# Layer border of a two-layer streaming encoder: the next layer's first weights loaded, split and used once inside the layer before

## The chip, the cores and the metric

One core of a Trainium2 chip runs the whole kernel as one program. The metric is the device time of one execution in microseconds; several executions are timed and the median is taken.

## What is computed

Two trunk layers of a streaming encoder act on 1,152 rows of 1,024 numbers: 1,024 rows of one new stream and 16 rows of each of eight running streams. Both layers share one shape:

```python
# x: (rows, 1024), float32
m = mixer(x @ w_in)                       # layer 0: latent attention and retention
                                          # layer 1: windowed attention and gated linear attention
x = layer_norm(ALPHA * x + m @ w_out)
f = (silu(conv(x @ w_up_a)) * conv(x @ w_up_b)) @ w_down
x = layer_norm(ALPHA * x + f)
```

The windowed attention of layer 1 projects every row onto two groups of columns, one for each key and value head: 256 columns of queries, 64 of keys, 64 of values and 16 of a gate input that the gated attention uses. One group is a matrix of 1,024 x 400.

## The kernel before, in words

**Tiles and halves.** Rows go in nine tiles of 128: tiles 0 to 7 are the new stream, tile 8 holds the eight running ones. Columns go in eight chunks of 128 (`KD` = 8). A matrix product in float32 quality is made of three products of rounded halves: each operand is split into `hi`, its value rounded to fp32r by ScalarE (ACT), and `lo`, the rest, by a subtraction on GpSimd (POOL) or VectorE (DVE). `mm3` (lines 133 to 137) issues hi x hi, hi x lo and lo x hi for one chunk into one PSUM bank; a tile against 400 columns is 24 matmuls.

**Queues and order.** Each phase is written as one block with a function for each engine, and every engine works through its own list in order. Waits between engines are semaphores, written out by hand. SyncE (SP) issues all the DMAs. A phase ends when every engine has come to the end of its list; then the next block begins.

**End of layer 0** (`phase_trunk`, lines 2012 to 3041). The down projection goes by 11 pairs of weight chunks, with all nine tiles in each pair. The last two pairs are taken tile by tile (`tail_first` and `tail_down`, lines 2448 to 2456): tile t sums into banks 2(t % 3) and 2(t % 3) + 1, first with pair 9 (the odd buffers), then with pair 10 (the even ones). DVE adds the sum to the residual (`tail_add`, line 3015) and takes mean and variance (`fnorm.stats`), ACT takes the root (line 1971). For tiles 0 to 6 ACT normalises and POOL multiplies by the gain and adds the bias (lines 2004 and 2009); for tiles 7 and 8 DVE does this in two passes, `centre` (line 1988) and `finish` (line 1994). SP stores each normalised tile for layer 1 (line 2262).

Layer 1 wants the rows transposed and split. So four tiles behind the adds, PE transposes tile t with eight small matmuls (`f_t`, line 2445), ACT rounds the transposed tile (`f_hi`, line 2728) and DVE subtracts (`f_lo`, line 3019). `f_t(4)` comes right behind the last down matmuls and `f_t(5)` to `f_t(8)` after it:

```python
f_banks = lambda t: 0 if t in (4, 6, 8) else 6                    # 2092
                if t == 4:                                         # 2440, in f_t
                    pe.wait_ge(ad, ADDED + 7)
                elif t:
                    pe.wait_ge(fxlo, t if t < 4 else t - 1)
```

Two bank pairs serve the transposes of tiles 4 to 8 (banks 0 and 1, and 6 and 7), and a transpose waits until `f_lo` of an earlier tile has emptied its pair.

**Start of layer 1** (`phase_swa`, lines 1403 to 1938). The windowed attention projects the tiles in the order 8, 0, 1, ... 7 for the first group, then again for the second; the n-th projection writes bank n % 2. SP first issues the loads of the first group's eight weight chunks (`Split.load`, line 112, a ring of four places, so the last four wait for subtractions), then nine loads of constants; ACT rounds each chunk (line 117), POOL and DVE subtract the even and the odd ones (lines 126 and 1823), and PE's projections wait chunk by chunk. The constants end with `wa` (line 1479); ahead of the last three SP waits until POOL has cleared two buffers (lines 1511 and 1513), and DVE waits for all of the constants before it does anything with a projection (line 1910). ACT copies a projection's values (line 1722), DVE rotates queries and keys (lines 1835 to 1839), PE transposes them (line 1559), and scores follow:

```python
                elif s < TILES:                                    # 1685, PE's loop over slots
                    project(s, range(KD - 2 if shared(s) else KD))
                if 1 <= s <= TILES:
                    transposes(s - 1)
```

The second group's weights are loaded into the ring behind the constants and split while the last tile of the first group is projected.

Of the kernel before, what the change touches and what calls it, by code (L numbers as in the profile page):

```python
# [91 lines left out]
class Split:  # L92

    def __init__(self, c, name, n, width, src, ring=4, base=None):
        self.c, self.n, self.width, self.src, self.ring = c, n, width, src, ring
        self.size = 4 * width * (ring + 2 * n)
        if base is None:
            base = (c.nc.sbuf_base + 31) // 32 * 32  # L100
            c.sb(name + "_place", [P, (base - c.nc.sbuf_base + self.size) // 4])
        self.raw = c.nc.alloc_sbuf_tensor_at(name + "_raw", [P, ring, width], F, offset=base)
        self.hi = c.nc.alloc_sbuf_tensor_at(name + "_hi", [P, n, width], R, offset=base + 4 * width * ring)
        self.lo = c.nc.alloc_sbuf_tensor_at(name + "_lo", [P, n, width], R, offset=base + 4 * width * (ring + n))
# [1297 lines left out]

def phase_swa(c, G):

# [5 lines left out]
    W = 400  # L1410
    w = Split(c, "swaw", KD, W, lambda i, k: A["w_swa"][i, k])
    qk = c.sb("swa_qk", [P, 3, 320])
# [4 lines left out]
    PTs = c.sb("swa_pT", [P, 2, 8, P])  # L1417
    cK = c.sb("swa_cachekT", [HD + 8, NB * P])
    cV = c.sb("swa_cachev", [P, NB, HD])
    tab = c.sb("swa_tab", [P, NT, 32])  # L1420
    ta = c.sb("swa_ta", [P, 5, 16])
# [44 lines left out]
    with nc.Block() as block:  # L1466
        @block.sync
        def _(sp):
            w.load(sp, 0)
            sp.dma_start(tab[:], A["swa_tab"]).then_inc(cl, 16)  # L1470
# [10 lines left out]
            sp.dma_start(cV[:], A["c_swa_v"][0]).then_inc(cvl, 16)  # L1481
            w.load(sp, 1)
            for n in ("k", "v"):
# [23 lines left out]
        @block.gpsimd  # L1507
        def _(pool):
            w.free_slots(pool)
            G.w.free_slots(pool)  # L1510
            nc.gpsimd.memset(gaT, 1.0).then_inc(on, 1)
            pool.wait_ge(on, 1)
            nc.gpsimd.memset(Pb[:], 0.0).then_inc(on, 1)
            w.make_lo(pool, nc.gpsimd, 0, 0)

            def keep(n):
                i, t = where(n)
                pool.wait_ge(qkr, n + 1)
# [5 lines left out]
            w.make_lo(pool, nc.gpsimd, 0, 1)  # L1524
            for n in (8, 9, 17):
                keep(n)
            G.w.make_lo(pool, nc.gpsimd, 0, 0)

        @block.tensor
        def _(pe):  # L1530
            def project(n, ks):
# [172 lines left out]
        def _(act):  # L1704
            def make_hi(i, ks):
                for k in ks:
                    if i:
                        if k < KD - 1:
                            act.wait_ge(cu, k + 1)
                        else:  # L1710
                            act.wait_ge(prj, NT)
                    w.make_hi(act, i, (k,))

# [36 lines left out]
            def step(m, rest=None):  # L1750
# [4 lines left out]
                if rest is not None:  # L1755
                    keep_v(rest)
                    if rest == TP:
                        make_hi(1, range(4, KD))
                if m < UNITS:
# [26 lines left out]
            act.wait_ge(on, 1)  # L1786
            make_hi(0, range(KD))
            for s in range(SLOTS):
# [5 lines left out]
                if s == TP:  # L1794
                    make_hi(1, range(4))
                if s < TILES and not shared(s):
# [19 lines left out]
        def _(dve):  # L1816
# [66 lines left out]
            def step(m, n=None, rest=None):  # L1883
# [4 lines left out]
                if rest is not None:  # L1888
                    rotate(rest)
                    if rest == TP:  # L1890
                        make_lo(1, (5, 7))
                if n is not None:
# [15 lines left out]

            make_lo(0, range(1, KD, 2))
            dve.wait_ge(cl, 112)  # L1910
            link(nc.vector.tensor_scalar(nsk[:], sk[:], -1.0, None, ALU.mult))
            for s in range(SLOTS):
# [3 lines left out]
                if s == TP:  # L1916
                    make_lo(1, (1, 3))
                if s < TILES and not shared(s):
# [92 lines left out]

def phase_trunk(c, block, layer, m, L):

# [77 lines left out]
    tail_pair = lambda t: t % 3  # L2091
    f_banks = lambda t: 0 if t in (4, 6, 8) else 6
    F_BEHIND = 4
# [79 lines left out]
    if True:  # L2173
        @block.sync
        def _(sp):
# [91 lines left out]
        def _(pool):  # L2267
# [84 lines left out]
            for t in range(NT - len(WHOLE)):  # L2352
                fnorm.scale(pool, t)
                if not by_dve(t):
                    fnorm.add_bias(pool, nc.gpsimd, t)

        @block.tensor
        def _(pe):
# [95 lines left out]
            def tail_first(t):  # L2454
                pe.wait_ge(ad, ADDED - 4 + 2 * t if t < 3 else ADDED + t - 2)
                tail_down(t, 1, True)

# [57 lines left out]
            for t in range(NT):  # L2515
                if t >= 2 and t + 1 < NT:
                    tail_first(t + 1)
                tail_down(t, 0, False).then_inc(dm, 1)
                if more and t >= F_BEHIND:
                    f_t(t - F_BEHIND)  # L2520
            if more:
                for t in range(NT - F_BEHIND, NT):
                    f_t(t)

        @block.scalar
        def _(act):
# [203 lines left out]
            for t in range(NT):  # L2730
# [316 lines left out]
def build(nc, A, mask_columns, stages=99):  # L3047
# [17 lines left out]
    with nc.cleanup_on_exit():  # L3065
# [16 lines left out]
        if stages > 2:  # L3082
            run(phase_mla_sample, M, W)
    with nc.cleanup_on_exit():
        c.sb("ret_pad", [P, max(aligned() - nc.sbuf_base, 4) // 4])
        X = MixWeights(c, 0, aligned())
        with nc.Block() as block:
            phase_trunk(c, block, 0, X, phase_linear(c, block, True, X, W))
    with nc.cleanup_on_exit():
# [8 lines left out]
        G.prj = c.sem("gla_projected")  # L3098
        run(phase_swa, G)
        X = MixWeights(c, 1, base)  # L3100
        with nc.Block() as block:
            phase_trunk(c, block, 1, X, phase_linear(c, block, False, X, G))

# [180 lines left out]
```

## Time and profile before

| | us |
|---|---|
| median of 3 runs | 2951.3 (2948.19 to 2952.25) |
| the profiled execution | 2951.78 |
| its span | 2949.8 |
| PE busy | 2816.7 (95%) |
| PE weight loads busy | 2494.7 (85%) |
| DVE busy | 1958.4 (66%) |
| ACT busy | 1101.1 (37%) |
| POOL busy | 1071.7 (36%) |

PE is TensorE's matmuls. Times in the trace count from the span's start. The granted clock is the share of TensorE's full clock of 2.4 GHz that it was given; 0.50 is the lower level, 1.2 GHz. In a line of the timeline the square bracket is the idle time ahead of an instruction and what ended it; matmuls are pipelined, so a start-to-start distance tells more than a length. Idle time of an engine that nothing waits for costs nothing.

### The profile page before, as it was taken

The page shows a single profiled execution, that of the slowest core. Times are in us where ns is not written, and L with a number is a line of the kernel's source. Part 1 is how long each engine was busy: PE and PEld are TensorE (multiplying, and loading weights), DVE is VectorE, ACT ScalarE, POOL GpSimd, SP SyncE. Part 2 cuts the span into 40 slices and gives each one's busy share as a digit, 9 for nine tenths or more (in the row PEclk, how much of TensorE's full clock was granted, in tenths as well). Part 3 has the DMA queues.
Part 4 walks back from the last instruction along what each step waited for, and adds up shares of the span by engine and source line. Part 5 has one row for each costly group of instructions (what it writes and reads, how often), then busy time and mean ns, then how long its engine had stood idle before and what let it go on. Part 6 is the DMA issues. An engine that isn't in the chain of part 4 may idle for free. (4 is left out here: it accounts for less than half of the span.)

```text
span 2949.8 us, 47456 instructions
## 1 busy us (share of the span) xinstructions
PE 2816.7 (95%) x16927; PEld 2494.7 (85%) x16927; DVE 1958.4 (66%) x3412; ACT 1101.1 (37%) x2112; POOL 1071.7 (36%) x854
## 2 busy tenths in 40 slices
PE   8899799998999999999998898998999999999997
PEld 7455578887899999998887798997899999998886
DVE  3466654566578888888556464455568888888556
ACT  5334542334353334332113464334344334332112
POOL 1244421112136666652225101122137666652224
PEclk9999899999999999999999998999999999999999
DMA  3100350113212212124222111113212112124222
GB/s 117 51 8 13 122 186 23 37 40 111 86 65 82 75 67 80 69 89 176 91 91 96 52 37 42 30 45 115 86 65 81 69 73 81 67 91 176 91 91 102
DMA packets 90615, 233.61 MB, mean 79 GB/s; under 512 B 21514, under 2 KB 35996, under 8 KB 89429
## 3 DMA queue, kind: packets, MB, share of 16 engines
q1 hardware_dynamic: 90484, 231.85, 22.6%
q8 instruction: 84, 1.38, 0.2%
q14 instruction: 47, 0.38, 0.0%
HBM read 181.97 MB, written 50.50 MB: 79 GB/s over the span
## 5 line engine op out<-in xcount | busy, mean ns | idle before, releaser
L135 PE MATMUL psum<-xT_hi,tk_w 128*128 128x320 f32 (+1 forms) x1536 | 453.7, 295 | 2.8 <-ACT tk_u L2560 2.8
L137 PE MATMUL psum<-xT_hi,tk_w 128*128 128x320 f32 (+1 forms) x1536 | 453.8, 295 | 0.0
L136 PE MATMUL psum<-xT_lo,tk_w 128*128 128x320 f32 (+1 forms) x1536 | 452.6, 295 | 0.0
L2297 POOL TENSOR_TENSOR tk_w<-tk_sums,tk_w 128x512 fp32r<-128x512 f32 x160 | 307.0, 1938 | 170.2 <-ACT tk_w L2580 170.2
L135 PEld LDWEIGHTS psum<-xT_hi,tk_w 128*128 128x128 f32 x1536 | 289.5, 188 | 3.1 <-issue 3.1
L136 PEld LDWEIGHTS psum<-xT_lo,tk_w 128*128 128x128 f32 x1536 | 289.7, 189 | 0.0
L137 PEld LDWEIGHTS psum<-xT_hi,tk_w 128*128 128x128 f32 x1536 | 289.0, 188 | 0.0
L135 PE MATMUL psum<-tk_t,tk_w 128*128 128x256 f32 x960 | 284.5, 296 | 3.2 <-POOL tk_w L2297 3.2
L137 PE MATMUL psum<-tk_t,tk_w 128*128 128x256 f32 x960 | 284.5, 296 | 0.0
L136 PE MATMUL psum<-tk_t,tk_w 128*128 128x256 f32 x960 | 283.7, 296 | 0.0
L2973 DVE TENSOR_TENSOR x_or_mix<-x_or_mix,psum 128x512 f32<-128x512 f32 x288 | 195.3, 686 | 130.0 <-PE psum L137 129.6
L2858 DVE TENSOR_TENSOR tk_u<-tk_u,psum 128x256 f32<-128x256 f32 (+1 forms) x600 | 184.2, 347 | 65.5 <-PE psum L137 64.5
L2297 POOL TENSOR_TENSOR tk_w<-tk_wraw,tk_w 128x512 fp32r<-128x512 f32 x120 | 183.0, 1539 | 80.0 <-ACT tk_w L2580 80.0
L2821 DVE SCALAR_TENSOR_TENSOR tk_c<-tk_u,tk_cw,tk_c 128x1168 f32<-128x1168 f32 x88 | 168.9, 1919 | 25.9 <-ACT tk_c L2589 25.6
L135 PEld LDWEIGHTS psum<-tk_t,tk_w 128*128 128x128 f32 x960 | 181.9, 189 | 3.8 <-POOL tk_w L2297 3.8
L2589 ACT ACTIVATE tk_c<-tk_u,tk_cw 128x1168 f32<-128x1168 f32 x88 | 120.0, 1366 | 169.8 <-DVE tk_u L2858 169.7
L136 PEld LDWEIGHTS psum<-tk_t,tk_w 128*128 128x128 f32 x960 | 182.1, 190 | 0.0
L137 PEld LDWEIGHTS psum<-tk_t,tk_w 128*128 128x128 f32 x960 | 181.5, 189 | 0.0
L607 POOL TENSOR_SCALAR mla_p<-mla_p,mla_ri 128x128 f32<-128x128 f32 (+7 forms) x64 | 110.1, 1723 | 194.0 <-DVE mla_ri L636 194.0
L135 PE MATMUL psum<-tk_d_even,tk_g_even 128*128 128x512 f32 x432 | 169.8, 393 | 7.2 <-DVE tk_g_even L2965 3.4
L2580 ACT ACTIVATE tk_w<-tk_sums 128x512 fp32r<-128x512 f32 x160 | 99.8, 628 | 203.5 <-PE psum L137 158.6
L136 PE MATMUL psum<-tk_d_even,tk_g_even 128*128 128x512 f32 x432 | 168.9, 391 | 0.0
(460 smaller groups left out, 7069.6 us busy)
## 6 DMA issues: line engine op xcount, KB each, us to landing
tk_wraw<-in_w_up SPq DMA_DIRECT2D x88, 512.0 KB, 4.2
ates_between_projections<-tk_g SPq DMA_DIRECT2D x44, 576.0 KB, 2.8
tk_graw<-ates_between_projections SPq DMA_DIRECT2D x44, 576.0 KB, 6.3
tk_draw<-in_w_down SPq DMA_DIRECT2D x44, 512.0 KB, 5.4
x_between_sublayers<-x_or_mix SPq DMA_DIRECT2D x18, 512.0 KB, 2.6
tk_resid<-x_between_sublayers SPq DMA_DIRECT2D x18, 512.0 KB, 7.5
s_ckv<-in_c_ckv SPq DMA_DIRECT2D x8, 1024.0 KB, 6.3
retw_raw<-in_w_ret SPq DMA_DIRECT2D x32, 256.0 KB, 3.4
```

The lines of the kernel that those rows point to most:

```text
L135: nc.tensor.matmul(out, a[0], b[0], start=first, stop=False)
L136: nc.tensor.matmul(out, a[0], b[1], start=False, stop=False)
L137: return nc.tensor.matmul(out, a[1], b[0], start=False, stop=last)
L607: nc.gpsimd.tensor_scalar(p, p, ri[:, u % 4:u % 4 + 1], None, ALU.mult).then_inc(scl, 1)
L2297: nc.gpsimd.tensor_tensor(W7[:, i, 1], src, W7[:, i, 0].bitcast(F), ALU.subtract).then_inc(wl, 1)
L2580: nc.scalar.activation(W7[:, i, 0], src, ACT.Copy).then_inc(wh, 1)
L2589: nc.scalar.activation(cv[:, ab, 2:], u[:, ab, 2:], ACT.Identity, bias=cw[:, ab, col4(j, 3)], scale=cw[:, ab, col4(j, 2)]).then_inc(c0, 1)
L2821: nc.vector.scalar_tensor_tensor(cv[:, ab, 2:], u[:, ab, 1:UW - 1], cw[:, ab, col4(j, 1)], cv[:, ab, 2:], ALU.mult, ALU.add).then_inc(cch, 1)
L2858: return nc.vector.tensor_tensor(out, x, view(PS[:, (2 * i + p) % 7, :]), ALU.add)
L2973: nc.vector.tensor_tensor(x, x, PS[:, n % 6, :], ALU.add).then_inc(ad, 1)
```

## The change

The first group's weights of layer 1 are loaded and split in layer 0's tail instead of at the start of layer 1, into memory that the tail has finished with. SP issues the eight loads behind the last pair's subtractions. The raw chunks go where the last pair's raw chunks lay; the halves go over the buffers of pair 9, so ACT waits for the last `tail_first` (semaphore `N.free`) before it rounds. ACT rounds four chunks behind the root of tile 7 and four behind that of tile 8; POOL makes all eight subtractions behind its last bias add. PE projects tile 0 (the second in layer 1's order) into bank 1, chunks 0 to 3 between `f_t(5)` and `f_t(6)`, and 4 to 7 between `f_t(6)` and `f_t(7)`. Tiles 4, 6 and 7 are transposed into banks 2, 4 and 2 in place of 0, 0 and 6, tile 8 into 6 in place of 0. In layer 1 the first load, split and the projection of tile 0 are gone; the second group's weights use the ring as the first did, and three constants lie at new addresses.

```diff
@@ Split.__init__: the halves can lie apart from the ring
-    def __init__(self, c, name, n, width, src, ring=4, base=None):
+    def __init__(self, c, name, n, width, src, ring=4, base=None, halves=None):
...
+        halves = base + 4 * width * ring if halves is None else halves
@@ phase_swa
-    w = Split(c, "swaw", KD, W, lambda i, k: A["w_swa"][i, k])
+    w = N.w
...
         def _(sp):
-            w.load(sp, 0)
             sp.dma_start(tab[:], A["swa_tab"]).then_inc(cl, 16)
...
-            w.load(sp, 1)
+            w.load(sp, 0)
...
             nc.gpsimd.memset(Pb[:], 0.0).then_inc(on, 1)
-            w.make_lo(pool, nc.gpsimd, 0, 0)
...
-                    if n % NT == 0:
-                        w.wait(pe, k, i)
+                    if n == NT:
+                        w.wait(pe, k)
...
-                    last.then_inc(prj, 1)
+                    last.then_inc(prj, 2 if n == 0 else 1)
...
-                elif s < TILES:
+                elif s < TILES and s != 1:
                     project(s, range(KD - 2 if shared(s) else KD))
...
-            make_hi(0, range(KD))
...
-            make_lo(0, range(1, KD, 2))
@@ phase_trunk
-    f_banks = lambda t: 0 if t in (4, 6, 8) else 6
+    f_banks = lambda t: {4: 2, 6: 4, 7: 2}.get(t, 6)
+    if more:
+        assert m.base == N.start, (m.base, N.start)
+        nraw = (m.at(tag + "next_raw0", 78848, [P, 5, 400]), m.at(tag + "next_raw1", 92160, [P, 3, 400]))
+    next_raw_of = lambda k: nraw[k // 5][:, k % 5, :]
...
             sp.dma_start(fb[:], A["ln_ffn_b"][layer].partition_broadcast(P)).then_inc(fgl, 16)
+            if more:
+                sp.wait_ge(dlv, 2 * PAIRS)
+                for k in range(KD):
+                    sp.dma_start(next_raw_of(k), A["w_swa"][0, k]).then_inc(N.ld, 16)
             for t in range(NT):
                 sp.wait_ge(*normed(t))
                 sp.dma_start(dst[t], XM[:, t, :]).then_inc(ys, 16)
...
                     fnorm.add_bias(pool, nc.gpsimd, t)
+            if more:
+                for k in range(KD):
+                    pool.wait_ge(N.hi, k + 1)
+                    nc.gpsimd.tensor_tensor(N.w.lo[:, k, :], next_raw_of(k), N.w.hi[:, k, :].bitcast(F), ALU.subtract).then_inc(N.lo, 1)
...
-                if t == 4:
-                    pe.wait_ge(ad, ADDED + 7)
+                if t in (4, 6):
+                    pe.wait_ge(ad, ADDED + 6 + t // 2)
                 elif t:
-                    pe.wait_ge(fxlo, t if t < 4 else t - 1)
+                    pe.wait_ge(fxlo, {5: 4, 7: 5, 8: 6}.get(t, t))
...
+            def project_next(ks):
+                for k in ks:
+                    pe.wait_ge(N.lo, k + 1)
+                    mm3(nc, PS[:, 1, 0:400], (xTh[:, k, 0:P], xTl[:, k, 0:P]), (N.w.hi[:, k, :], N.w.lo[:, k, :]), k == 0, k == KD - 1)
...
-                    tail_first(t + 1)
+                    first = tail_first(t + 1)
+                    if more and t + 2 == NT:
+                        first.then_inc(N.free, 1)
...
             if more:
-                for t in range(NT - F_BEHIND, NT):
-                    f_t(t)
+                f_t(5)
+                project_next(range(4))
+                f_t(6)
+                project_next(range(4, KD))
+                f_t(7)
+                f_t(8)
...
                 fnorm.root(act, t)
                 if t not in WHOLE:
                     fnorm.normalise(act, t)
+                elif more:
+                    if t == WHOLE[0]:
+                        act.wait_ge(N.free, 1)
+                        act.wait_ge(N.ld, 16 * KD)
+                    for k in range(4) if t == WHOLE[0] else range(4, KD):
+                        nc.scalar.activation(N.w.hi[:, k, :], next_raw_of(k), ACT.Copy).then_inc(N.hi, 1)
```

## Rows read from the trace of the kernel before

**Rows 1.** Windows: stretch, length, busy PE, PEld, DVE, ACT, POOL, clock, DMA, GB/s

```profile
1561.00:1563.60 2.60, 0.50 (x3) 0.10 (x2) 2.46 (x1) 1.06 (x2) 1.24 (x1) 1.00 0.11 32
...
1564.40:1567.60 3.20, 3.20 (x9) 2.53 (x8) 0.00 (x0) 0.00 (x0) 0.00 (x0) 0.50 0.13 44
...
1612.00:1628.00 16.00, 6.60 (x32) 5.50 (x32) 13.29 (x15) 4.27 (x5) 0.00 (x0) 0.68 0.22 88
1628.00:1648.00 20.00, 12.15 (x56) 11.38 (x57) 6.58 (x14) 7.13 (x15) 7.71 (x8) 0.74 0.61 168
...
1668.00:1700.00 32.00, 32.00 (x212) 29.68 (x211) 17.95 (x54) 17.47 (x63) 0.00 (x0) 1.00 0.00 1
```

**Rows 2.** Timeline of PE at the border: start, length, line, operation, idle before

```profile
1620.02 1.94 PE L2445 MATMUL psum<-ident,x_or_mix 128*128 128x128 f32 x8 [5.72 <-DVE xT_lo L3019]
1622.55 3.60 PE L2445 MATMUL psum<-ident,x_or_mix 128*128 128x128 f32 x16 [0.58 <-DVE xT_lo L3019]
1635.51 0.70 PE L135 MATMUL psum<-swaw_hi,xT_hi 128*128 128x400 f32 x1 [9.37 <-POOL swaw_lo L126]
...
1639.67 0.45 PE L135 MATMUL psum<-swaw_hi,xT_hi 128*128 128x400 f32 x1
...
1642.58 0.34 PE L135 MATMUL psum<-swaw_hi,xT_hi 128*128 128x400 f32 x1
...
1646.96 0.38 PE L1559 MATMUL psum<-ident,swa_qk 128*128 128x128 f32 x2
```

**Rows 3.** Timeline of SP's DMA issues, end of layer 0 and start of layer 1

```profile
1578.33 43.28 SPq L2262 DMA_DIRECT2D x_between_layers<-x_or_mix  x9
1629.93 7.68 SPq L112 DMA_DIRECT2D swaw_raw<-in_w_swa  x8
...
1640.12 0.29 SPq L1477 DMA_DIRECT2D swa_p<-in_swa_q_rows  x1
...
1641.08 0.24 SPq L1479 DMA_DIRECT2D swa_w_a<-in_w_a2b  x1
```

**Rows 4.** Timeline of ACT, the same stretch

```profile
1609.25 0.29 ACT L1971 ACTIVATE tk_f_mv<-tk_f_mv,tk_f_eps 128x1 f32<-128x1 f32 x1 [0.97 <-DVEq L1964]
1610.89 1.02 ACT L2728 ACTIVATE xT_hi<-psum 128x1024 fp32r<-128x1024 f32 x1 [1.35 <-PE psum L2445]
1617.27 0.30 ACT L1971 ACTIVATE tk_f_mv<-tk_f_mv,tk_f_eps 128x1 f32<-128x1 f32 x1 [5.35 <-DVEq L1964]
...
1633.81 2.05 ACT L117 ACTIVATE swaw_hi<-swaw_raw 128x400 fp32r<-128x400 f32 x4 [6.61 <-DMA swaw_raw<-in_w_swa]
```

**Rows 5.** Timeline of DVE, the same stretch

```profile
1596.57 1.23 DVE L3019 TENSOR_TENSOR xT_lo<-psum,xT_hi 128x1024 fp32r<-128x1024 f32 x1
...
1609.32 2.52 DVE L1988 SCALAR_TENSOR_TENSOR x_or_mix<-x_or_mix,tk_f_mv,tk_ffn_gain 128x1024 f32<-128x1024 f32 x1 [0.16 <-DVE tk_f_mv L1963]
...
1614.40 1.21 DVE L3015 TENSOR_TENSOR x_or_mix<-x_or_mix,psum 128x1024 f32<-128x1024 f32 x1
...
1617.33 1.28 DVE L1988 SCALAR_TENSOR_TENSOR x_or_mix<-x_or_mix,tk_f_mv,tk_ffn_gain 128x1024 f32<-128x1024 f32 x1 [0.15 <-DVE tk_f_mv L1963]
...
1627.23 1.22 DVE L3019 TENSOR_TENSOR xT_lo<-psum,xT_hi 128x1024 fp32r<-128x1024 f32 x1 [0.43 <-ACT xT_hi L2728]
...
1645.13 0.17 DVE L1911 TENSOR_SCALAR swa_negsink<-swa_sink 128x10 f32<-128x10 f32 x1 [3.38 <-DMA swa_w_a<-in_w_a2b]
```

**Rows 6.** Timeline of POOL, the same stretch

```profile
1595.64 2.41 POOL L2009 TENSOR_TENSOR x_or_mix<-x_or_mix,tk_ffn_bias 128x1024 f32<-128x1024 f32 x1
...
1608.37 2.39 POOL L2009 TENSOR_TENSOR x_or_mix<-x_or_mix,tk_ffn_bias 128x1024 f32<-128x1024 f32 x1
...
1631.35 1.81 POOL L1513 MEMSET swa_p<- 128x2048 f32 x1
...
1638.58 1.04 POOL L126 TENSOR_TENSOR swaw_lo<-swaw_raw,swaw_hi 128x400 fp32r<-128x400 f32 x1 [1.79 <-ACT swaw_hi L117]
```

**Rows 7.** DMA issues of 1540 to 1680: KB each, median us to landing

```profile
x_between_layers<-x_or_mix SPq DMA_DIRECT2D x9, 512.0 KB, 2.6
```

More of the change, by code:

```diff
@@ L102, in __init__ @@
         self.raw = c.nc.alloc_sbuf_tensor_at(name + "_raw", [P, ring, width], F, offset=base)
-        self.hi = c.nc.alloc_sbuf_tensor_at(name + "_hi", [P, n, width], R, offset=base + 4 * width * ring)
-        self.lo = c.nc.alloc_sbuf_tensor_at(name + "_lo", [P, n, width], R, offset=base + 4 * width * (ring + n))
+        halves = base + 4 * width * ring if halves is None else halves
+        self.hi = c.nc.alloc_sbuf_tensor_at(name + "_hi", [P, n, width], R, offset=halves)
+        self.lo = c.nc.alloc_sbuf_tensor_at(name + "_lo", [P, n, width], R, offset=halves + 4 * width * n)
         self.ld = [c.sem(f"{name}_loaded{s}") for s in range(ring)]
@@ L1400, in phase_linear, with phase_swa @@
     return out
-def phase_swa(c, G):
+def phase_swa(c, G, N):
     nc, A, PS = c.nc, c.A, c.PS
     W = 400
-    w = Split(c, "swaw", KD, W, lambda i, k: A["w_swa"][i, k])
+    w = N.w
+    early = N.start + 18944 + 6400
+    assert nc.sbuf_base <= early - 6400
+    tab = nc.alloc_sbuf_tensor_at("swa_tab", [P, NT, 32], F, offset=early)
+    cK = nc.alloc_sbuf_tensor_at("swa_cachekT", [HD + 8, NB * P], F, offset=early + 1152)
+    cV = nc.alloc_sbuf_tensor_at("swa_cachev", [P, NB, HD], F, offset=early + 1152 + 4096)
+    c.sb("swa_skip", [P, (N.start + 32768 + 25600 - nc.sbuf_base) // 4])
     qk = c.sb("swa_qk", [P, 3, 320])
@@ L1417, in phase_swa @@
     PTs = c.sb("swa_pT", [P, 2, 8, P])
-    cK = c.sb("swa_cachekT", [HD + 8, NB * P])
-    cV = c.sb("swa_cachev", [P, NB, HD])
-    tab = c.sb("swa_tab", [P, NT, 32])
     ta = c.sb("swa_ta", [P, 5, 16])
@@ L1523, in _ @@
             keep(0)
-            w.make_lo(pool, nc.gpsimd, 0, 1)
+            w.make_lo(pool, nc.gpsimd, 0, 0)
             for n in (8, 9, 17):
@@ L1704, in _, with make_hi @@
         def _(act):
-            def make_hi(i, ks):
+            def make_hi(ks):
                 for k in ks:
[L1707 to L1712, printed above, removed]
+                    if k < KD - 1:
+                        act.wait_ge(cu, k + 1)
+                    else:
+                        act.wait_ge(prj, NT)
+                    w.make_hi(act, 0, (k,))
             def keep_v(n):
@@ L1757, in step @@
                     if rest == TP:
-                        make_hi(1, range(4, KD))
+                        make_hi(range(4, KD))
                 if m < UNITS:
@@ L1794, in _ @@
                 if s == TP:
-                    make_hi(1, range(4))
+                    make_hi(range(4))
                 if s < TILES and not shared(s):
@@ L1890, in step @@
                     if rest == TP:
-                        make_lo(1, (5, 7))
+                        make_lo(0, (5, 7))
                 if n is not None:
@@ L1916, in _ @@
                 if s == TP:
-                    make_lo(1, (1, 3))
+                    make_lo(0, (1, 3))
                 if s < TILES and not shared(s):
@@ L2009, in add_bias, with phase_trunk @@
         ops.tensor_tensor(x, x, self.bias, ALU.add).then_inc(done or self.xr, 1)
-def phase_trunk(c, block, layer, m, L):
+def phase_trunk(c, block, layer, m, L, N):
     nc, A, PS = c.nc, c.A, c.PS
@@ L2455, in tail_first @@
                 pe.wait_ge(ad, ADDED - 4 + 2 * t if t < 3 else ADDED + t - 2)
-                tail_down(t, 1, True)
+                return tail_down(t, 1, True)
+            def project_next(ks):
+                for k in ks:
+                    pe.wait_ge(N.lo, k + 1)
+                    mm3(nc, PS[:, 1, 0:400], (xTh[:, k, 0:P], xTl[:, k, 0:P]), (N.w.hi[:, k, :], N.w.lo[:, k, :]), k == 0, k == KD - 1)
             mix_t(0)
@@ L3083, in build @@
             run(phase_mla_sample, M, W)
+    N = Bag()
+    N.start = aligned() + 32
+    N.w = Split(c, "swaw", KD, 400, lambda i, k: A["w_swa"][1, k], base=N.start + 18944, halves=N.start + 32768)
+    N.ld, N.hi, N.lo, N.free = (c.sem("swaw_first_" + n) for n in ("loaded", "hi", "lo", "place_free"))
     with nc.cleanup_on_exit():
@@ L3087, in build @@
         with nc.Block() as block:
-            phase_trunk(c, block, 0, X, phase_linear(c, block, True, X, W))
+            phase_trunk(c, block, 0, X, phase_linear(c, block, True, X, W), N)
     with nc.cleanup_on_exit():
@@ L3098, in build @@
         G.prj = c.sem("gla_projected")
-        run(phase_swa, G)
+        run(phase_swa, G, N)
         X = MixWeights(c, 1, base)
         with nc.Block() as block:
-            phase_trunk(c, block, 1, X, phase_linear(c, block, False, X, G))
+            phase_trunk(c, block, 1, X, phase_linear(c, block, False, X, G), None)
 def rope_angles(pos, dim, theta):
```

## Prediction

> **What bounds the kernel now.** The page comes first. PE is busy 2816.7 of 2949.8 us, and in the chain that ended last nearly all named time is PE's, so only a stretch where PE stands idle can give time back. The stretches by window show one at the layer border: PE works 32.00 of 32 us inside the attention of layer 1, but 6.60 of 16 us at the end of layer 0's down projection and 12.15 of 20 us across the border, where the granted clock is 0.68 and 0.74 instead of 1.00 [rows 1]. PE's timeline says what ends each pause: layer 0's late transposes wait for `f_lo` (5.72 us ahead of `f_t(6)`), then 9.37 us pass until the first weights of layer 1 are split [rows 2]. In that second wait stand a barrier, a load, a rounding and a subtraction: SP issues the first load at 1629.93 (B from here on), ACT rounds at 1633.81, PE starts at 1635.51 [rows 2 to 4]. The first transposes of layer 1, from which its old order of work runs on unchanged, start at 1646.96, which is B + 17.03.
>
> **Loads.** Eight loads of 200 KB move to SP's queue, behind the wait for the last pair's subtractions and ahead of the nine stores of layer 0, the first of which goes at 1578.33 [rows 3]. PE's own wait for those subtractions ends at 1563.6 [rows 1]. The same eight issues, with waits in between, took 7.68 us at the border [rows 3], so they are out by 1571.3, 7 us before that store. ACT needs them at 1609.5, and 38 us of down matmuls lie between: cost 0. Were that cover gone, the 7.68 us would delay stores, whose last lands unwaited for. The second half's loads keep their place behind the constants, and their readers still come nine tiles later: 0. New addresses and bank pairs issue nothing.
>
> **Rounding on ACT.** Eight copies of 0.51 us (2.05 for four) [rows 4]. Four follow `root(7)`, from 1609.54 to 1611.6, and push `f_hi(4)` back from 1610.89; its reader `f_lo(4)` comes on DVE behind `centre(8)`, which ends at 1618.61 [rows 4, 5], so that costs 0. Four follow `root(8)`, from 1617.57 to 1619.6; `f_hi(5)`, which stood there, then ends at 1620.6, while DVE comes to `f_lo(5)` only after `f_lo(4)` (1.22) and `finish(8)` (1.28 like `centre(8)`), at about 1621.2: 0 again, with 0.6 us of cover. Past that, `f_lo(5)` to `f_lo(8)` and the border slip one for one.
>
> **Subtractions on POOL.** Eight of 1.04 us, free to start when POOL's last bias add ends at 1610.76 [rows 6]. They meet `centre` and `finish` of tiles 7 and 8 on DVE. The rows price a meeting: `centre(7)` beside that bias add takes 2.52 us, `centre(8)` with POOL idle 1.28, while `f_lo`, which reads PSUM, takes 1.23 beside a bias add and 1.22 alone [rows 5, 6]. So DVE's instructions with both inputs in SBUF wait for POOL's, by anything from 0 to 1.04 us; I take 0.6 for `finish(7)` and again for `finish(8)`, and the subtractions wait as long for the DVE instruction that they meet. The first four end at about 1616.7. The eighth ends at 1622.3 if nothing collides (from 1618.1, four of 1.04), and at 1624.5 with `root(8)` 0.6 late and about 1.6 of one `centre` and one `finish` in the way.
>
> `centre(7)` ended at 1611.84, 1.08 us after the bias add's end, though alone it takes 1.28 [rows 5, 6]: the two overlap by 0.2. The Trainium skill (SBUF — State Buffer, section "SBUF: two separate sides") says that a VectorE instruction with two SBUF inputs and a GpSimd instruction that reads SBUF exclude each other for the whole instruction. The wait agrees with it, the 0.2 us do not; by the rule alone three meetings would cost 0.6 us more and the sum below would be 2945.1.
>
> **PE at the end of layer 0.** `f_t(6)` no longer waits for `f_lo(4)` (until 1620.02) but for tail add 8, which ended at 1615.61 [rows 2, 5] and now ends at 1616.2, and for twelve new matmuls queued ahead of it. The 3 us gained end in a new wait: the other twelve stand ahead of `f_t(7)` and `f_t(8)` and need POOL's eighth subtraction. What follows that sets the end: three matmuls (0.55 us at 0.18 apart, 1.0 at 0.33), sixteen transposes (3.60 us at the clock of then, 1.8 at twice that) [rows 2], and the last `f_hi` and `f_lo`, which end at 1628.45, 2.30 us after the last transposes [rows 2, 5]. From 1622.3 or 1624.5 that gives 1627.0, 1629.2, 1629.2 or 1631.4 against 1628.45: from -1.4 to +3.0 us. I take **+1.2**, a little above the middle, since the rows show the collision and the low clock both.
>
> **The border.** After it PE has split weights at once, and only tile 8 is left to project. The old 24 matmuls that started cold ran twelve from 1635.51 to 1639.67 (0.33 us apart), and the 24 of tile 0 took 1642.58 to 1646.96 (0.18 apart) [rows 2]. I price the new ones alike: B + 0.3 + 4.16 + 2.2 + 0.2 for the last to drain, B + 6.9. A value copy and a rotation, together about 1.4, bring the transposes to B + 8.3: a gain of 8.7. But the constants come into sight. SP waits for POOL's memsets (1631.35 + 1.81, B + 3.23), then issues two row loads and last `wa`, 0.96 us after the first of them: B + 4.2 [rows 3, 6]. How soon it lands bounds DVE. The old `wa` was issued at 1641.08 and released DVE at 1645.13, 4.05 us later [rows 3, 5]; a store of layer 0 took 2.6 [rows 7]. At 2.6 the projection still ends last, gain 8.7; at 4.05 DVE starts at B + 8.25, transposes at B + 9.6, gain 7.4. I take **8.0**, the middle, as less traffic stands ahead of it than in the old row. The last unknown is the clock. PE now pauses 1.5 to 2.8 us before those transposes; after a pause of 2.10 us at 1561 the granted clock was 0.50 for 3.2 us [rows 1]. A repeat costs nine matmuls 0.15 us each, 1.4 us; none costs 0, which the forecast takes.
>
> **Sum.** +1.2 - 8.0 = -6.8 us. The profiled execution took 2951.78 us (span 2949.8 and 2.0 around it), so it would take 2944.98; it stands 0.5 above the median of the three runs (2951.3), so the forecast is **2944.5 us**. What a measurement of this kernel can tell from no change is about 0.2%, 5.9 us.
>
> **The rivals.**
> Late tail: collisions and low clock both, tail +3.0, and a gain of 7.5: -4.5, 2946.8. For it: the clock of 0.68 in the old tail [rows 1]. Against it: PE has more to do there now.
> Constants take the place of the weights: gain 7.4, less 1.4 for the clock, tail +1.2: -4.8, 2946.5. The change would then not do what it says, since the early projection of tile 0 had covered that landing. For it: the 4.05 us [rows 3, 5]; against it: eight big loads stood ahead of it then.
> Clock stays up through the border: tail -1.0, gain 8.5: -9.5, 2941.8. Against it: some 4 us without matmuls at the barrier, and the clock after the 2.10 us [rows 1].
> The other side: every DVE instruction holds POOL off, not only those with two SBUF inputs. Then each of the last four subtractions waits about 1.25 us: from 1618.7, 4 x 2.29 gives 1627.9, and with 6.9 us of matmuls, transposes and copies 1634.8, or +6.4. Two such waits among the first four make `root(8)` 2.5 later, so +8.9, and against 8.0 the kernel is 0.9 slower, 2952.2. It decides from a tail 8.0 us longer on. Against it stands `f_lo` at 1.23 us beside POOL [rows 5, 6].
>
> **How the numbers follow.** Forecast 0.55, late tail 0.17, constants 0.14, clock up 0.09, other side 0.05. The forecast's own spread is its two unknowns, -5.0 to -8.5; three quarters of it lie past 5.9 us, 0.41, with 0.09 of the clock case and 0.03 from the two middle cases: faster 0.53. Most of the other side is within 0.2%, so slower 0.04 and same 0.43. The range 2941.0 to 2949.0 holds the first four cases with 1 to 2 us for the spread of the runs (2948.19 to 2952.25), and leaves out the rest.
>
> **What would show it.** Right: the last `f_lo` of layer 0 ends about 1 us later than 1628.45, PE's first matmul of layer 1 stands under 0.5 us behind the new phase's first DMA issue, the transposes 8 to 9 us behind it instead of 17.03, and POOL's eighth subtraction ends near 1624. Wrong: subtractions that end past 1626, DVE released by `wa` later than B + 8.3, or matmuls 0.33 us apart after the first transposes of layer 1. A difference outside 1560 to 1665 would belong to no step here.

## The result and the profile after

| | us | executions |
|---|---|---|
| kernel before, median (lowest to highest) | 2948.45 (2945.14 to 2952.25) | 8 |
| changed kernel, median (lowest to highest) | 2939.89 (2936.18 to 2943.24) | 8 |
| changed kernel, the profiled execution | 2937.73, span 2935.9 | 1 |

The ratio is 0.9974, with an interval of 0.9965 to 0.9984: faster by 4.7 to 10.3 us. The sum of the prediction, -6.8 us, lies inside that; the time of 2939.89 us lies 1.1 us below the range's lower end. The changed kernel's page, its first lines (busy time, share of the span, instructions):

```profile
span 2935.9 us, 47457 instructions
PE 2810.2 (96%) x16927; PEld 2491.0 (85%) x16927; DVE 1955.7 (67%) x3408; ACT 1100.3 (37%) x2112; POOL 1081.8 (37%) x858
```

The span is 13.9 us shorter than that of the profiled execution before. Only part of it belongs to the change. Matching instructions of the two traces by name and shape shows where the shift grows: 4.0 us stand before the tail of layer 0 begins and 1.6 us at its first pauses, both in code that the change leaves alone; 6.2 us between the start of `f_t(3)` and the first transposes of layer 1, where the change lies; 2.1 us behind that, again in code left alone. The windows of the changed kernel (columns as in [rows 1]):

```profile
180.00:200.00 20.00, 17.40 (x100) 10.43 (x100) 11.93 (x29) 9.16 (x25) 11.30 (x7) 1.00 0.06 19
1552.00:1570.00 18.00, 16.45 (x73) 13.34 (x72) 10.22 (x14) 6.49 (x8) 6.86 (x3) 1.00 0.48 160
1616.00:1626.00 10.00, 5.12 (x23) 4.33 (x22) 5.04 (x5) 2.05 (x2) 2.22 (x2) 0.80 0.13 52
1626.27:1632.10 5.83, 5.80 (x17) 5.76 (x18) 0.00 (x0) 0.00 (x0) 2.86 (x2) 0.50 0.27 64
1632.00:1642.00 10.00, 8.42 (x48) 7.62 (x47) 3.47 (x14) 6.30 (x16) 0.41 (x2) 0.99 0.42 136
...
1780.00:1830.00 50.00, 41.88 (x288) 39.60 (x289) 16.83 (x44) 19.57 (x53) 7.19 (x9) 0.90 0.17 50
```

The same first two stretches of the kernel before:

```profile
180.00:200.00 20.00, 17.68 (x72) 10.37 (x72) 9.39 (x23) 6.98 (x21) 10.12 (x6) 0.74 0.02 7
1552.00:1570.00 18.00, 15.90 (x63) 12.68 (x63) 7.21 (x6) 5.72 (x6) 5.05 (x2) 0.91 0.37 140
```

In 180 to 200 us both kernels run the same program, and the granted clock was 0.74 in one execution and 1.00 in the other; in the same 20 us PE got through 72 matmuls and through 100. The shift between the two grows by 4.0 us there; about 0.9 us lost before it and as much gained behind it cancel. In 1552 to 1570 the old execution lost its clock for 3.2 us behind a pause of 2.10 us [rows 1]; in the new one the pause was 1.6 us and the clock stayed at 1.00. That is the 1.6 us. The early loads fall into that stretch, but they are not the reason: `banks` below, which has none, kept 1.00 there too, behind a pause of 1.30 us.

Now the change itself. PE's timeline of the changed kernel (start, length, line, operation, idle time ahead and what ended it); L2456 are the `f_t`, L136 to L138 are `mm3`, L1561 the first transposes of layer 1:

```profile
1600.57 1.03 PE L2456 MATMUL psum<-ident,x_or_mix 128*128 128x128 f32 x8
...
1607.65 1.30 PE L2456 MATMUL psum<-ident,x_or_mix 128*128 128x128 f32 x8 [2.40 <-DVE xT_lo L3047]
1608.61 0.68 PE L136 MATMUL psum<-swaw_hi,xT_hi 128*128 128x400 f32 x1
...
1612.31 1.03 PE L2456 MATMUL psum<-ident,x_or_mix 128*128 128x128 f32 x8
1614.30 0.45 PE L136 MATMUL psum<-swaw_hi,xT_hi 128*128 128x400 f32 x1 [0.95 <-POOL swaw_lo L2366]
...
1617.27 0.45 PE L136 MATMUL psum<-swaw_hi,xT_hi 128*128 128x400 f32 x1 [1.16 <-POOL swaw_lo L2366]
...
1618.27 0.46 PE L136 MATMUL psum<-swaw_hi,xT_hi 128*128 128x400 f32 x1 [0.19 <-POOL swaw_lo L2366]
...
1619.19 3.28 PE L2456 MATMUL psum<-ident,x_or_mix 128*128 128x128 f32 x16
1626.30 0.67 PE L136 MATMUL psum<-swaw_hi,xT_hi 128*128 128x400 f32 x1 [3.83 <-PEq L3116]
...
1632.11 0.41 PE L138 MATMUL psum<-swaw_hi,xT_lo 128*128 128x400 f32 x1
...
1633.26 0.34 PE L138 MATMUL psum<-swaw_hi,xT_lo 128*128 128x400 f32 x1
1635.15 0.44 PE L1561 MATMUL psum<-ident,swa_qk 128*128 128x128 f32 x2 [1.55 <-DVE swa_qk L1839]
```

Three things are to be seen. `f_t(6)` waits for nothing any more (1612.31), where it had waited 5.72 us [rows 2]. The second half of the early projection waits chunk by chunk for POOL, and the sixteen transposes of `f_t(7)` and `f_t(8)` stand behind it, though their rows are normalised and their banks are free (by `f_lo(4)` at 1614.61 and `f_lo(5)` at about 1617.4). They run 3.28 us, close to the 3.60 us of [rows 2], at a granted clock of 0.57. And the 9.37 us ahead of the first projection in [rows 2] have become 3.83, which the barrier ends.

POOL's timeline of the changed kernel, the eight subtractions:

```profile
1605.13 5.98 POOL L2366 TENSOR_TENSOR swaw_lo<-tk_next_raw,swaw_hi 128x400 fp32r<-128x400 f32 x4
1612.81 5.41 POOL L2366 TENSOR_TENSOR swaw_lo<-tk_next_raw,swaw_hi 128x400 fp32r<-128x400 f32 x4 [1.70 <-ACT swaw_hi L2763]
```

DVE's timeline of the same kernel; L1993 is `finish`, L3047 `f_lo`, L1910 the first instruction that waits for the constants:

```profile
1607.61 1.60 DVE L1993 SCALAR_TENSOR_TENSOR x_or_mix<-x_or_mix,tk_f_mv,tk_ffn_bias 128x1024 f32<-128x1024 f32 x1
...
1614.71 1.62 DVE L1993 SCALAR_TENSOR_TENSOR x_or_mix<-x_or_mix,tk_f_mv,tk_ffn_bias 128x1024 f32<-128x1024 f32 x1
1616.25 2.34 DVE L3047 TENSOR_TENSOR xT_lo<-psum,xT_hi 128x1024 fp32r<-128x1024 f32 x2
1622.19 2.60 DVE L3047 TENSOR_TENSOR xT_lo<-psum,xT_hi 128x1024 fp32r<-128x1024 f32 x2 [3.60 <-ACT xT_hi L2750]
1633.26 0.17 DVE L1910 TENSOR_SCALAR swa_negsink<-swa_sink 128x10 f32<-128x10 f32 x1 [8.47 <-DMA swa_w_a<-in_w_a2b]
1634.05 0.41 DVE L1835 COPY swa_qk<-psum 128x240 f32<-128x240 f32 x1 [0.62 <-ACT swa_v L1723]
```

SP's DMA issues in the same kernel, the loads of the weights (the first of the eight lies ahead of this view), the stores, and the constants of layer 1:

```profile
1559.87 3.28 SPq L2266 DMA_DIRECT2D tk_next_raw<-in_w_swa  x7
1572.71 43.96 SPq L2269 DMA_DIRECT2D x_between_layers<-x_or_mix  x9
1626.27 0.33 SPq L1473 DMA_DIRECT2D swa_tab<-in_swa_tab  x1
...
1630.46 0.24 SPq L1482 DMA_DIRECT2D swa_w_a<-in_w_a2b  x1
```

The loads are out 9.6 us before the first store, against 7 foreseen. POOL's groups of four take 5.98 and 5.41 us where four alone would take 4.16 [rows 6]: they meet DVE, as expected. The last `f_lo` ends at 1624.79, counted from `f_t(3)` 1.94 us later than before. The border is B = 1626.27. `wa` is issued at B + 4.19 and lets DVE go 2.80 us later, and DVE then still idles 0.62 us for the copy of the projection's values: the constants do not set the end here, the projection does.

### The profile page after: what moved, and what is told of

Same layout as the page of the kernel before. It is cut to its first block and busy times, and to the rows that moved or that the text cites. A ratio compares the mean times of both kernels' runs of the same rounds, so it can differ in the third digit from the quotient of the medians.

```text
span 2935.9 us, 47457 instructions
## 1 busy us (share of the span) xinstructions
PE 2810.2 (96%) x16927; PEld 2491.0 (85%) x16927; DVE 1955.7 (67%) x3408; ACT 1100.3 (37%) x2112; POOL 1081.8 (37%) x858
## 5 line engine op out<-in xcount | busy, mean ns | idle before, releaser
L136 PE MATMUL psum<-xT_hi,tk_w 128*128 128x320 f32 (+1 forms) x1536 | 453.6, 295 | 2.8 <-ACT tk_u L2582 2.8
L138 PE MATMUL psum<-xT_hi,tk_w 128*128 128x320 f32 (+1 forms) x1536 | 453.7, 295 | 0.0
L136 PEld LDWEIGHTS psum<-xT_hi,tk_w 128*128 128x128 f32 x1536 | 289.4, 188 | 3.1 <-issue 3.1
L138 PEld LDWEIGHTS psum<-xT_hi,tk_w 128*128 128x128 f32 x1536 | 288.9, 188 | 0.0
L136 PE MATMUL psum<-tk_t,tk_w 128*128 128x256 f32 x960 | 284.4, 296 | 3.3 <-POOL tk_w L2304 3.3
L138 PE MATMUL psum<-tk_t,tk_w 128*128 128x256 f32 x960 | 284.4, 296 | 0.0
L2304 POOL TENSOR_TENSOR tk_w<-tk_wraw,tk_w 128x512 fp32r<-128x512 f32 x120 | 183.1, 1540 | 80.1 <-ACT tk_w L2602 80.1
L136 PEld LDWEIGHTS psum<-tk_t,tk_w 128*128 128x128 f32 x960 | 181.9, 189 | 3.9 <-POOL tk_w L2304 3.9
L138 PEld LDWEIGHTS psum<-tk_t,tk_w 128*128 128x128 f32 x960 | 181.4, 189 | 0.0
L136 PE MATMUL psum<-tk_d_even,tk_g_even 128*128 128x512 f32 x432 | 168.8, 391 | 5.9 <-DVE tk_g_even L2993 3.1
```

Of the source, the lines that this page charges most:

```text
L136: nc.tensor.matmul(out, a[0], b[0], start=first, stop=False)
L138: return nc.tensor.matmul(out, a[1], b[0], start=False, stop=last)
L2304: nc.gpsimd.tensor_tensor(W7[:, i, 1], src, W7[:, i, 0].bitcast(F), ALU.subtract).then_inc(wl, 1)
```

## The experiments

All times below count from the start of `f_t(3)` (1600.57 in the changed kernel's trace, 1606.17 before), since what precedes it differs between executions of one kernel. B is the first DMA issue of layer 1, "DVE free" the end of its wait for `wa`, "transposes" the first of layer 1. The ratios are to the kernel before on the same chip, with their interval; the first four experiments ran on one chip (kernel before: median 2947.62, 2940.49 to 2956.11 in 31 executions), and the last four on another (2946.93, 2939.83 to 2953.64 in 24).

| kernel | last `f_lo` | B | DVE free | transposes | median us | ratio |
|---|---|---|---|---|---|---|
| before | 22.28 | 23.76 | 38.96 | 40.79 | | |
| changed | 24.22 | 25.70 | 32.69 | 34.58 | 2939.89 | 0.9974 (0.9965 to 0.9984) |
| again | 24.23 | 25.70 | 33.04 | 34.64 | 2944.01 | 0.9987 (0.9975 to 0.9998) |
| banks | 20.65 | 22.12 | 37.58 | 39.29 | 2945.74 | 0.9992 (0.9982 to 1.0001) |
| noproj | 21.28 | 22.75 | 29.84 | 34.11 | 2939.70 | 0.9978 (0.9968 to 0.9988) |
| order | 20.41 | 21.88 | 28.65 | 29.96 | 2938.86 | 0.9973 (0.9960 to 0.9985) |
| order2 | 20.40 | 21.87 | 29.55 | 30.86 | 2938.84 | 0.9970 (0.9958 to 0.9982) |
| order_wa | 20.42 | 21.89 | 28.09 | 29.40 | 2938.46 | 0.9970 (0.9958 to 0.9982) |
| order_warm | 20.40 | 22.07 | 28.93 | 30.24 | 2941.77 | 0.9981 (0.9970 to 0.9992) |
| order_wa_warm | 20.41 | 22.10 | 28.52 | 29.82 | 2939.92 | 0.9974 (0.9964 to 0.9984) |

**again: the changed kernel once more, unaltered.** It asks how much of the 13.9 us comes back.

> The changed kernel unchanged, timed anew against the kernel before. Theory A (the change is worth the 6 to 7 us that the border shows; the rest of the 8.6 us between the medians is the spread of executions): from the start of f_t(3) the last f_lo of layer 0 ends after 24 us and the first transposes of layer 1 start after 34.6 us (before: 22.3 and 40.8), each within 1.5 us; ratio 0.9975, within 0.9965 to 0.9985. The code ahead of the tail is the same in both, and its time differs by several us from one execution to the next. Rival B (the change gives more than the border shows, through something later or earlier): the code ahead of the tail takes the same time in every execution within 1 us, and the ratio stays at 0.997 or below.

Measured: 2944.01 us in the middle of 12 executions (2938.05 to 2948.68), 4.1 us above the first eight of the same program. From `f_t(3)` to the transposes the two traces agree within 0.06 us. What differs lies ahead: the down tail's first add stood at 1562.63 us in the first trace and at 1566.92 in this one. The windows of this execution show it:

```profile
180.00:200.00 20.00, 17.41 (x71) 10.23 (x72) 9.27 (x23) 7.58 (x21) 9.51 (x6) 0.74 0.03 8
1552.00:1570.00 18.00, 16.70 (x74) 13.53 (x73) 8.51 (x9) 5.97 (x7) 5.07 (x2) 1.00 0.69 238
```

The clock of 0.74 near 190 us is back in the same program, and the shift between the two traces grows by 3.96 us between 175 and 200 us. So those 4 us are no effect of the change. Nor are the 2.1 us behind the transposes: from the start of `f_t(3)` to the transposes this execution gains 6.15 us on the kernel before, and behind them it loses 0.25. The expected ratio ended at 0.9985 and 0.9987 came out, a miss by 0.0002 with an interval that overlaps.

**banks: the kernel before with the three bank pairs alone.**

```diff
-    f_banks = lambda t: 0 if t in (4, 6, 8) else 6
+    f_banks = lambda t: {4: 2, 6: 4, 7: 2}.get(t, 6)
...
-                if t == 4:
-                    pe.wait_ge(ad, ADDED + 7)
+                if t in (4, 6):
+                    pe.wait_ge(ad, ADDED + 6 + t // 2)
                 elif t:
-                    pe.wait_ge(fxlo, t if t < 4 else t - 1)
+                    pe.wait_ge(fxlo, {5: 4, 7: 5, 8: 6}.get(t, t))
```

> The kernel before with the three bank pairs alone (banks and waits of the transposes as changed, no early weights). Theory A: f_t(6) starts at about 9.7 us after f_t(3) begins instead of 13.85, f_t(8) 1.8 us sooner than before, last f_lo at 20.5 instead of 22.3; first transposes of layer 1 at 39 instead of 40.8; ratio 0.9994. Rival E (f_lo on DVE follows its own list and sets the end, so banks give nothing): last f_lo at 22.3 within 0.5, ratio 1.000.

Measured: the last `f_lo` 1.63 us earlier than before, the transposes 1.50. PE's timeline of this kernel:

```profile
1609.52 1.94 PE L2445 MATMUL psum<-ident,x_or_mix 128*128 128x128 f32 x8 [1.46 <-DVE x_or_mix L3015]
...
1616.31 1.94 PE L2445 MATMUL psum<-ident,x_or_mix 128*128 128x128 f32 x8 [0.58 <-DVE xT_lo L3019]
1627.82 0.70 PE L135 MATMUL psum<-swaw_hi,xT_hi 128*128 128x400 f32 x1 [9.58 <-POOL swaw_lo L126]
```

`f_t(6)` waits 1.46 us for the tail's add in place of 5.72 for `f_lo` [rows 2], and the old 9.58 us for the split weights stay. So the banks are worth 1.5 us of the 6.2, and in the changed kernel the tail is slower for all that: something gives back 3.6 us (24.22 against 20.65).

**order: the early projection moved behind the transposes that it held up.**

```diff
                 f_t(6)
-                project_next(range(4, KD))
                 f_t(7)
+                project_next(range(4, 6))
                 f_t(8)
+                project_next(range(6, KD))
```

> The changed kernel with PE's last list reordered: f_t(7) directly behind f_t(6), and f_t(8) between new matmuls 4 to 5 and 6 to 7. Theory A (the tail grew by 1.9 us because f_t(7) and f_t(8) stand behind the twelve matmuls that wait for POOL's last subtractions): the last f_lo ends 3.5 us earlier than in the changed kernel, about 20.7 us after f_t(3) begins, and the first transposes of layer 1 start at about 31 us instead of 34.6; ratio 0.9964. Rival C (the norms and subtractions on DVE and POOL are the end of the tail whatever PE does): last f_lo within 0.7 us of the changed kernel's 24.2, ratio 0.9975.

Measured: the last `f_lo` 3.81 us earlier than in the changed kernel, the transposes 4.62. PE's timeline of this kernel:

```profile
1615.65 1.07 PE L2456 MATMUL psum<-ident,x_or_mix 128*128 128x128 f32 x8 [1.39 <-DVE xT_lo L3048]
...
1618.50 1.06 PE L2456 MATMUL psum<-ident,x_or_mix 128*128 128x128 f32 x8 [0.69 <-DVE xT_lo L3048]
...
1623.39 0.67 PE L136 MATMUL psum<-swaw_hi,xT_hi 128*128 128x400 f32 x1 [2.73 <-PEq L3117]
...
1631.43 0.44 PE L1561 MATMUL psum<-ident,swa_qk 128*128 128x128 f32 x2 [2.12 <-DVE swa_qk L1839]
```

Both ends came earlier than expected (20.7 and 31). `f_t(7)` and `f_t(8)` take 1.07 and 1.06 us, at the upper clock, and the barrier's pause is 2.73 us instead of 3.83; behind it nine matmuls are 0.33 us apart and not eighteen. So the changed kernel's tail is late because its transposes stand behind POOL's eighth subtraction, at the lower clock.

**noproj: the changed kernel without the early projection.** Tile 0 is projected in layer 1 again; the weights are still loaded and split early.

```diff
-                    last.then_inc(prj, 2 if n == 0 else 1)
+                    last.then_inc(prj, 1)
...
-                elif s < TILES and s != 1:
+                elif s < TILES:
...
                 f_t(5)
-                project_next(range(4))
                 f_t(6)
-                project_next(range(4, KD))
                 f_t(7)
```

> The changed kernel without the early projection: weights loaded and split in the tail as changed, but tile 0 projected in layer 1 as in the kernel before. Theory A: nothing then waits for POOL on PE, so the last f_lo ends about 20.3 us after f_t(3) begins (2 us sooner than before, 3.9 sooner than changed); in layer 1 48 matmuls instead of 24 go ahead of the first transposes, which start 11.3 us behind the first DMA issue instead of 8.9; together 33.1 us after f_t(3) against 34.6 changed, ratio 0.997, so the early projection gives nothing as placed. Rival D (the early projection saves its 4.4 us because PE only filled its waits): first transposes at 38 to 39 us, ratio 0.999.

Measured: the last `f_lo` 2.95 us earlier than in the changed kernel, B to the transposes 11.36 us instead of 8.88, the transposes 0.47 us earlier. Tail and transposes came 1.0 us later than expected (20.3 and 33.1). PE's timeline of this kernel:

```profile
1618.37 1.94 PE L2456 MATMUL psum<-ident,x_or_mix 128*128 128x128 f32 x8 [0.91 <-DVE xT_lo L3045]
1624.14 0.67 PE L136 MATMUL psum<-swaw_hi,xT_hi 128*128 128x400 f32 x1 [3.83 <-PEq L3114]
```

As it was placed, the early projection costs the tail more than it gives the border; the early loads and splits earn what is left, 39.29 - 34.11 = 5.2 us over the banks alone. Against `banks` the last `f_lo` is 0.63 us later: that is the whole price of the loads, roundings and subtractions in the tail, and the two longer `finish` (1.59 and 1.60 us against 1.29 and 1.28) account for it. Placed as in `order`, the projection does not lengthen the tail but shortens it: `f_t(8)` starts 17.02 us behind `f_t(3)` here and 17.03 there, but takes 1.94 us here and 1.06 there, where projection matmuls fill PE's pauses, and the last `f_lo` ends 0.87 us earlier there.

**order2, order_wa: what bounds the border once the tail is repaired.** `order2` is `order` again; `order_wa` adds the constants' last load ahead of SP's wait for POOL's memsets:

```diff
             sp.dma_start(cK[HD:HD + 8, :], A["swa_c_rows"]).then_inc(cl, 16)
+            sp.dma_start(wa, A["w_a2b"]).then_inc(cl, 16)
             sp.wait_ge(on, 2)
...
-            sp.dma_start(wa, A["w_a2b"]).then_inc(cl, 16)
```

> The reordered kernel once more, beside the next three. From the start of tail add 7: last f_lo at 20.2 us, first transposes of layer 1 at 29.8 us (changed kernel 24.0 and 34.4), within 1 us. Ratio 0.9965 by the traces (40.6 to 29.8 us, 10.8 of 2948); if the medians differ from that by more, they do so by code that is the same in both, where the granted clock differs from one execution to the next: 4 us or so at 180 to 200 us, 1.6 at 1552 to 1570.

> The reordered kernel with the last constant, wa, issued ahead of SP's wait for POOL's memsets. Theory F (with the tail mended, the constants set the start of layer 1): DVE is released about 1.3 us sooner, 5.5 us behind the first DMA issue instead of 6.8 to 7.3, and the first transposes start at 7.5 instead of 8.1, now behind the projection; scores at 10.2 instead of 10.8. Rival G (the projection at the low clock sets it anyway): transposes at 8.1 as before.

Measured: DVE is free 6.77 us behind B in `order`, 7.68 in `order2` and 6.20 in `order_wa`, and the transposes follow 1.31 us later in all three, so in this order the constants set the end. `order_wa` missed its expected release (5.5 us) and met its transposes (7.5). DVE's timeline of `order`:

```profile
1630.12 0.17 DVE L1910 TENSOR_SCALAR swa_negsink<-swa_sink 128x10 f32<-128x10 f32 x1 [8.24 <-DMA swa_w_a<-in_w_a2b]
1630.33 0.41 DVE L1835 COPY swa_qk<-psum 128x240 f32<-128x240 f32 x1
```

The same of `order2`:

```profile
1629.05 0.17 DVE L1910 TENSOR_SCALAR swa_negsink<-swa_sink 128x10 f32<-128x10 f32 x1 [9.15 <-DMA swa_w_a<-in_w_a2b]
```

And of `order_wa`:

```profile
1625.97 0.17 DVE L1910 TENSOR_SCALAR swa_negsink<-swa_sink 128x10 f32<-128x10 f32 x1 [7.67 <-DMA swa_w_a<-in_w_a2b]
```

The copy of `swa_qk` follows at once, with no wait for ACT's copy of the values, unlike the 0.62 us in the changed kernel. Issued 1.75 us earlier (at B + 2.45, not 4.20), `wa` frees DVE 0.57 or 1.48 us earlier, since it now takes 3.75 us and not 2.57 or 3.48.

**order_warm, order_wa_warm: the lower clock at the border.** Eight matmuls of no use behind the last chunk keep PE busy longer ahead of the barrier:

```diff
                 project_next(range(6, KD))
+                for _ in range(8):
+                    nc.tensor.matmul(PS[:, 0, 0:400], xTh[:, 0, 0:P], N.w.hi[:, 0, :], start=True, stop=True)
```

> The reordered kernel with eight matmuls of no use added behind PE's last list of layer 0 (they write a bank that the next phase overwrites; the output is the same), so that PE pauses 1.5 us instead of 2.7 before layer 1. If the clock then holds, the 24 matmuls of tile 8 end about 4.5 us behind the first DMA issue instead of 5.8. Theory F: transposes stay at 8.1 to 8.4 all the same, because DVE waits for wa until 6.8 to 7.3. Rival G: transposes at 6.8.

> Both edits. Theory F: each alone gives 0 to 0.6 us, both together 1.1: DVE released at 5.5 us, projection done at 4.5, transposes at 6.9 us behind the first DMA issue, scores no later than 10.2 since the rounding of the rows on ACT (2.1 us) comes next. Rival G: the same as the useless matmuls alone. If the clock falls in spite of the eight matmuls, both rivals give 7.5.

Measured: the clock stays up over the barrier, all 24 matmuls of tile 8 are 0.18 us apart, and the transposes still come 8.17 us behind B (8.08 in `order`). That the eight matmuls keep the clock up is not shown: in `order_wa`, without them, the 24 matmuls are 0.18 us apart as well, behind a pause of 2.75 us, while in `order2` the clock fell behind the second of them. PE's timeline of `order_warm`:

```profile
1618.59 1.62 PE L2548 MATMUL psum<-swaw_hi,xT_hi 128*128 128x400 f32 x8
1621.70 0.42 PE L136 MATMUL psum<-swaw_hi,xT_hi 128*128 128x400 f32 x1 [1.49 <-PEq L3119]
...
1625.97 0.34 PE L138 MATMUL psum<-swaw_hi,xT_lo 128*128 128x400 f32 x1
1629.83 0.69 PE L1561 MATMUL psum<-ident,swa_qk 128*128 128x128 f32 x2 [3.51 <-DVE swa_qk L1839]
...
1630.59 0.68 PE L136 MATMUL psum<-swaw_hi,xT_hi 128*128 128x400 f32 x1
1631.07 0.54 PE L137 MATMUL psum<-swaw_lo,xT_hi 128*128 128x400 f32 x1
```

A projection that ends earlier only waits longer, 3.51 us, and behind that pause the clock falls where it had stayed up: the next tile's matmuls are 0.33 us apart, and the first scores come 13.08 us behind B against 10.78. In `order_wa_warm` the pause is 3.05 us, the clock falls six matmuls into the next tile, and the scores come at 11.44 against 10.41 in `order_wa`. It missed what was expected of it: DVE was freed 6.42 us behind B and not 5.5, the transposes came at 7.72 and not 6.9, since `wa` took 3.97 us. Neither helps.

**The best version** is `order` or `order_wa`. At the transposes they stand 3.7 to 5.2 us ahead of the changed kernel. Not all of that lasts. Span against span, `order` ran 3.74 us ahead of the changed kernel's trace at 1775 us and 1.35 at 1825, `order2` 4.82 and 2.31. It goes in the unchanged end of the windowed attention, where the clock was 0.90 in the changed kernel (above) and 0.86 in `order`, whose window is this:

```profile
1780.00:1830.00 50.00, 43.44 (x284) 41.30 (x283) 17.06 (x48) 18.46 (x50) 7.18 (x9) 0.86 0.16 45
```

The timed ratios of `order`, `order2` and `order_wa` (0.9970 to 0.9973) have intervals wholly below 1; below the changed kernel's two (0.9974 and 0.9987) they lie by less than the intervals can tell, so what is left of the lead is read from the traces alone.

## Why the prediction missed

**The level: the step that failed.** The sum was put against the one profiled execution, 2951.78 us, and against a median of three runs, 2951.3, and the range then allowed "1 to 2 us for the spread of the runs". That was the error: the starting level stood too high, and the range left too little room for it. Over eight executions the kernel before has its median at 2948.45, over 31 and 24 others at 2947.62 and 2946.93, so the three had fallen 3 to 4 us high; and single executions reach from 2939.83 to 2956.11. With the same sum from 2948.45 the forecast would have been 2941.65, 1.8 us above the measured time, and a range moved down with it (2938.2 to 2946.2) would have held the measured time. So 2.85 of the 4.6 us between forecast and result are the level; the other 1.8 lie within the interval of the ratio. The changed kernel's own level is no firmer: the same program timed again gave 2944.01, inside the range as stated. One source could be seen ahead of time: the clock of 0.74 near 190 us, worth 4 us, though one trace can't tell that it varies. The prediction shows no window ahead of 1561 us. It had said that a difference outside 1560 to 1665 belongs to none of its steps, and 4.0 and 2.1 of the 13.9 us between the profiled executions stand outside.

**The sum: -6.8 foreseen, -6.2 by the trace** (40.79 to 34.58). The timed ratios, 0.9974 and 0.9987, put it at -7.7 and -3.8 us, with intervals that both hold -6.2.

**Loads and rounding at 0:** held. The loads end 9.6 us ahead of the first store, and `f_lo(5)` and `f_lo(6)` follow `finish(8)` at once (1616.25).

**Subtractions on POOL:** `finish` of tiles 7 and 8 took 1.60 and 1.62 us where `banks` has 1.29 and 1.28, so about 0.33 us each and not 0.6. The eighth subtraction ended 17.65 us behind `f_t(3)`, which is 1623.82 in the old trace's time, between the 1622.3 and 1624.5 of the working. The Trainium skill (SBUF — State Buffer, section "SBUF: two separate sides") has a VectorE instruction with two SBUF inputs and a GpSimd instruction that reads SBUF exclude each other for the whole instruction, whichever starts first. The trace agrees but for a small overlap: the third subtraction ended at 1610.12, so with its 1.04 us it began at 1609.08, 0.13 us before `finish(7)` ended at 1609.21.

**The tail: +1.2 foreseen, +1.94 measured.** This is the term that was mis-sized. Behind the eighth subtraction stood 0.97 us to the transposes, 3.28 us of transposes and 2.32 us to the last `f_lo`'s end, 6.57 in all: nearly the whole of the lower clock's price (1.0, 3.6, 2.3). The value taken lay near the middle of two clock levels, and the row of the old tail at 0.68 [rows 1] should have weighed more. `order` shows what that order cost, 3.8 us.

**The border: 8.0 foreseen, 8.15 measured, but by another road.** PE started at B + 0.03 instead of 0.3. Eighteen matmuls ran 0.33 us apart and not twelve, 0.9 us more, and the projection ended 7.3 us behind B and not 6.9; the copy and the rotation took about 1.5, close to the 1.4 foreseen. The 0.7 us taken off for the constants was not needed: `wa` was 2.80 us on the way. So the agreement of the total is luck: a term too small and a term too large cancel. The clock did not fall again behind the pause of 1.55 us: 0.99 in 1632 to 1642.

**The rivals.** Late tail: half true, the lower clock came and one part of the collision. Constants in place of the weights: not in this kernel, but in `order`, where they set the end; there the gain at the border itself is 17.03 - 8.08 = 8.95. Clock up through the border: no, 0.50 from 1626.27 to 1632.10. The other side: no, `f_lo` beside POOL took 2.34 us for two, 1.17 each (3.48 for three in `banks`, with POOL idle), and the eighth subtraction came in time.

## What to carry to other kernels

Put a forecast against many executions of the kernel before, or give the range their full spread; a change of 0.2% is sized from the trace between two events that frame it. Work that fills an engine's pause must not stand in its queue ahead of work that is already ready: here the early projection held up sixteen transposes for a subtraction, and behind them it cost the tail nothing (`order`: 20.41 us against 20.65 in `banks`). When one of two late things is repaired, look for the other at once, before speeding the first one further.

## What the runs showed of the hardware

The granted clock of one and the same stretch of program differs between executions of one kernel: 1.00 or 0.74 in 180 to 200 us, worth 4 us, in two executions of an identical program. It was 0.74 in all four traces of the first chip and 1.00 in all four of the second, so the chip may have a part in it; against a fixed 4 us by chip stand the medians, 2938.86 and 2938.84 us for `order` and `order2`, 2947.62 and 2946.93 for the kernel before. A pause does not tell alone whether the clock falls behind it. `order` and `order2` are one program, and `f_t(5)` waits 2.40 us in both; in `order` the clock fell behind it for nine matmuls, in `order2` it stayed up (PE's timelines, `order` first):

```profile
1608.56 1.33 PE L2456 MATMUL psum<-ident,x_or_mix 128*128 128x128 f32 x8 [2.40 <-DVE xT_lo L3048]
1606.57 1.06 PE L2456 MATMUL psum<-ident,x_or_mix 128*128 128x128 f32 x8 [2.40 <-DVE xT_lo L3048]
```

After 2.12 us ahead of the transposes in `order` the next matmuls stayed 0.18 us apart; after 2.10 us in the kernel before [rows 1] and 2.40 us in the changed kernel the clock was 0.50 for some 3.2 us. Behind the barrier's pauses it stayed up throughout (2.75 us, `order_wa`), fell after two matmuls for ten (2.73 us, `order2`), or was low at once, for nine matmuls (2.73 us, `order`), for sixteen (3.83 us, `noproj`) and for eighteen (3.83 us, the changed kernel). And a gain at one place can move the low clock to another: 2.4 us of what `order` gained were lost again some 170 us later, in code that nobody had touched; which event there decided it was not tried.
